# Mixture-of-experts kernel: two rows a token, mixed by TensorE, become one row a token, summed by the scatter

## What was changed

The table of weights is written to DRAM by ScalarE; for each block GpSimd gathers the 128 weights of its rows by a second indirect DMA, and VectorE multiplies them into the gated product. The scatter goes to one row a token and adds (`compute_op=ALU.add`) to what stands there; rows of `acc_d` are cleared during the stage that makes `x1`. The last stage loads `acc_d`, one row a token, and its TensorE mixing is gone; the gate product reads SBUF on VectorE. Padding lanes go to 128 rows of their own, in `h2_d` and `acc_d`. The core of the diff:

```diff
+        def clear_sums(t):
+            for h in range(2):
+                sp.dma_start(acc_d[ds(t * P + h * (PAD_ROWS // 2), PAD_ROWS // 2), :], zero_rows[:]).then_inc(sem("pads_out"), 16)
...
         for t in range(TT):
-            sp.dma_start(yp[t][:], yv[:, t]).then_inc(sem(Y_IN[t][0]), 16)
+            sp.dma_start(acc[:, t, :], acc_d[t * P:(t + 1) * P, :]).then_inc(sem(Y_IN[t][0]), 16)
...
+        def weights_in(g):
+
+            nc.gpsimd.tensor_copy(wi, choice_idx[:, ds(g, 1)]).then_inc(sem("wi_ready"), 1)
+            pool.wait_ge(sem("wi_ready"), g + 1)
+            pool.sem_inc(sem("row_dmas"), 1)
+            nc.gpsimd.indirect_dma_start(w_row, None, weight_d, bass.IndirectOffsetOnAxis(ap=wi, axis=0)).then_inc(sem("w_row_in"), 16)
...
-            nc.gpsimd.indirect_dma_start(y_d, bass.IndirectOffsetOnAxis(ap=si[:, 0:1], axis=0), y_sb[:], None).then_inc(sem("y_out"), 16)
+            nc.gpsimd.indirect_dma_start(acc_d, bass.IndirectOffsetOnAxis(ap=si, axis=0), y_sb[:], None, compute_op=ALU.add).then_inc(sem("y_out"), 16)
...
         with pool.Fori(1, total) as g:
             pool.wait_ge(sem("xgT_done"), g + 2)
             gather_block(g + 2)
+            pool.wait_ge(sem("h_ready"), g + 1)
+            weights_in(g + 1)
             scatter_block(g - 1)
             pool.wait_ge(sem("y_out"), 16 * g)
             pool.sem_inc(sem("y_free"), 1)
...
+        act.wait_ge(sem("pair_weights"), 1)
+        by_choice = weight_d[0:2 * SEQ, :].rearrange("(t p k) a -> p t (k a)", p=P, k=2)
+        act.dma_start(by_choice, pair_w[:], allow_slow_non_contiguous=True).then_inc(sem("weights_out"), 16)
...
-        link(nc.vector.tensor_scalar(gather_idx[:], scatter_idx[:], 1, None, ALU.logical_shift_right))
+        link(nc.vector.tensor_scalar(row_idx[:], choice_idx[:], 1, None, ALU.logical_shift_right))
+        link(nc.vector.tensor_scalar(idx_f[:], idx_f[:], -float(SEQ), None, ALU.add))
+        link(nc.vector.tensor_copy(row_f[:], row_idx[:, 0:MAX_BLOCKS]))
+        link(nc.vector.tensor_tensor(row_f[:], row_f[:], idx_f[:], ALU.max))
+        link(nc.vector.tensor_copy(row_idx[:, 0:MAX_BLOCKS], row_f[:]))
...
         def block_head(g):
             dve.wait_ge(sem("silu_done"), g + 1)
-            nc.vector.tensor_tensor(hg[:], hg[:], PS[1][:], ALU.mult).then_inc(sem("h_ready"), 1)
+            dve.wait_ge(sem("w_row_in"), 16 * (g + 1))
+            nc.vector.scalar_tensor_tensor(hg[:], hg[:], w_row, PS[1][:], ALU.mult, ALU.mult).then_inc(sem("h_ready"), 1)
...
+        def gate_rows(t):
+            dve.wait_ge(sem(Y_IN[t][0]), Y_IN[t][1])
+            nc.vector.tensor_tensor(acc[:, t, :], acc[:, t, :], gt2b[:], ALU.mult).then_inc(sem("gated_rows"), 1)
+
         def add_residual(t):
-            dve.wait_ge(sem("mixed"), t + 1)
...
-        for t in range(TT):
-            pe.wait_ge(sem("mixers"), t + 1)
-            pe.wait_ge(sem(Y_IN[t][0]), Y_IN[t][1])
-            wait(pe, sem("gated_rows"), t - MIXERS + 1)
-            for j in range(2):
-                for k in range(2):
-                    last = nc.tensor.matmul(PS[2 * (t % MIXERS) + j][:], mixers[t % MIXERS][k][:], yp[t][:, k, j * 512:(j + 1) * 512], start=(k == 0), stop=(k == 1))
-            last.then_inc(sem("mixed"), 1)
```

More of the change, by code:

```diff
@@ L43 @@
 FIRST_MOD = 4
-MIXERS = 4
 W_LOADS = 1 + 7 * 16 // 2
@@ L127, in body @@
     x1_d = dram("x1_d", [SEQ, D])
-    h2_d = dram("h2_d", [SEQ + PAD_ROWS // 2, D])
-    y_d = dram("y_d", [2 * SEQ + PAD_ROWS, D])
+    h2_d = dram("h2_d", [SEQ + PAD_ROWS, D])
+    acc_d = dram("acc_d", [SEQ + PAD_ROWS, D])
+    weight_d = dram("weight_d", [2 * SEQ + PAD_ROWS, 1])
     class Plan:
@@ L252, in body @@
     pair_w = tables("pair_w", [P, TT, 2])
-    scatter_idx = tables("scatter_idx", [P, MAX_BLOCKS + 2], I32)
-    gather_idx = tables("gather_idx", [P, MAX_BLOCKS + 2], I32)
+    choice_idx = tables("choice_idx", [P, MAX_BLOCKS + 2], I32)
+    weight_cols = tables("weight_cols", [P, 2])
+    w_row, pad_w = (weight_cols[:, i:i + 1] for i in range(2))
+    row_idx = tables("row_idx", [P, MAX_BLOCKS + 2], I32)
     expert_of = tables("expert_of", [1, MAX_BLOCKS + 1], I32)
@@ L321, in body @@
     idx_f = m6("idx_f", [P, MAX_BLOCKS])
+    row_f = m6("row_f", [P, MAX_BLOCKS])
     m8 = Plan(tables.at)
@@ L331, in body @@
     gi = m8("gi", [P, 1], I32)
-    si = m8("si", [P, 1], I32)
+    at_hand = m8("at_hand", [P, 2], I32)
+    si, wi = (at_hand[:, i:i + 1] for i in range(2))
     dn_hi = m8("dn_hi", [P, KE, D], F32R)
@@ L348, in body @@
     gfb = early("gfb", [P, D])
+    acc = Plan(gu_at)("acc", [P, TT, D])
     m9 = Plan(tables.at)
-    front = (6, 8, 2)
-    yp = [m9(f"yp{t}", [P, 2, D]) for t in range(front[0])]
-    mixers = [[m9(f"mixer{r}{k}", [P, P]) for k in range(2)] for r in range(MIXERS)]
     ssq3 = m9("ssq3", [P, TT])
@@ L356, in body @@
     rstd3 = m9("rstd3", [P, TT])
[L357 to L360, removed]
+    assert m9.at <= gu_at and early.at <= nc.sbuf_usable_end
     bank = [ctx.enter_context(nc.psum_tensor(f"bank{i}", [P, 512], F32)) for i in range(3)]
@@ L651, in _ @@
                 sp.wait_ge(sem("zero_rows"), 1)
-                sp.dma_start(h2_d[SEQ:SEQ + PAD_ROWS // 2, :], zero_rows[:]).then_inc(sem("pads_out"), 16)
+                for at in (SEQ, SEQ + PAD_ROWS // 2):
+                    sp.dma_start(h2_d[at:at + PAD_ROWS // 2, :], zero_rows[:]).then_inc(sem("pads_out"), 16)
+                for t in (TT - 2, TT - 1, TT):
+                    clear_sums(t)
         def tile_out(t, c):
@@ L670, in _ @@
             sp.wait_ge(sem(f"x1_out{c}"), 32 * (TT // 2))
-        sp.wait_ge(sem("pads_out"), 16)
+        sp.wait_ge(sem("pads_out"), 16 * (2 + 2 * (TT + 1)))
         sp.sem_inc(sem("h2_stored"), 1)
@@ L724, in _ @@
             sp.dma_start(t[:], row.broadcast_to([P, D])).then_inc(sem("rows_in"), 16)
-        yv = y_d[0:2 * SEQ, :].rearrange("(t p two) n -> p t two n", p=P, two=2)
         ov = out.rearrange("a (t p) n -> p (a t) n", p=P)
@@ L735, in _ @@
                 sp.wait_ge(sem("out_ready"), t + 1)
-            sp.dma_start(ov[:, t, :], yp[t][:, 0, :]).then_inc(sem("out_stored"), 16)
+            sp.dma_start(ov[:, t, :], acc[:, t, :]).then_inc(sem("out_stored"), 16)
         sp.wait_ge(sem("out_stored"), 16 * TT)
@@ L855, in gather_block @@
         def gather_block(g):
-            nc.gpsimd.tensor_copy(gi[:], gather_idx[:, ds(g, 1)]).then_inc(sem("gi_ready"), 1)
+            nc.gpsimd.tensor_copy(gi[:], row_idx[:, ds(g, 1)]).then_inc(sem("gi_ready"), 1)
             pool.wait_ge(sem("gi_ready"), g + 1)
@@ L859, in gather_block @@
             nc.gpsimd.indirect_dma_start(xg[:], None, h2_d, bass.IndirectOffsetOnAxis(ap=gi[:, 0:1], axis=0)).then_inc(sem("xg_in"), 16)
+        def weights_in(g):
[3 more added lines that the diff above has]
+            nc.gpsimd.indirect_dma_start(w_row, None, weight_d, bass.IndirectOffsetOnAxis(ap=wi, axis=0)).then_inc(sem("w_row_in"), 16)
         def scatter_block(g):
-            nc.gpsimd.tensor_copy(si[:], scatter_idx[:, ds(g, 1)]).then_inc(sem("si_ready"), 1)
+            nc.gpsimd.tensor_copy(si, row_idx[:, ds(g, 1)]).then_inc(sem("si_ready"), 1)
             pool.wait_ge(sem("si_ready"), g + 1)
@@ L865, in scatter_block @@
             pool.sem_inc(sem("row_dmas"), 1)
-            nc.gpsimd.indirect_dma_start(y_d, bass.IndirectOffsetOnAxis(ap=si[:, 0:1], axis=0), y_sb[:], None).then_inc(sem("y_out"), 16)
+            nc.gpsimd.indirect_dma_start(acc_d, bass.IndirectOffsetOnAxis(ap=si, axis=0), y_sb[:], None, compute_op=ALU.add).then_inc(sem("y_out"), 16)
         pool.sem_inc(sem("y_free"), 1)
         gather_block(0)
+        pool.wait_ge(sem("weights_out"), 32)
+        weights_in(0)
         pool.wait_ge(sem("xgT_done"), 1)
@@ L873, in _ @@
         gather_block(2)
+        pool.wait_ge(sem("h_ready"), 1)
+        weights_in(1)
         with pool.Fori(1, total) as g:
@@ L882, in _ @@
         pool.wait_ge(sem("xg_in"), 16 * (total + 2))
+        pool.wait_ge(sem("w_row_in"), 16 * (total + 1))
         pool.sem_inc(sem("experts_done"), 1)
@@ L888, in _ @@
                 pool.wait_ge(sem("normed"), t + 1)
-                nc.gpsimd.tensor_tensor(yp[t][:, 0, :], yp[t][:, 0, :], gfb[:], ALU.mult).then_inc(sem("out_ready"), 1)
+                nc.gpsimd.tensor_tensor(acc[:, t, :], acc[:, t, :], gfb[:], ALU.mult).then_inc(sem("out_ready"), 1)
     @block.scalar
@@ L1151, in _ @@
             nc.scalar.activation(t[:], t[:], ACT.Exp).then_inc(sem("exponentials"), 1)
+        act.wait_ge(sem("pair_weights"), 1)
+        by_choice = weight_d[0:2 * SEQ, :].rearrange("(t p k) a -> p t (k a)", p=P, k=2)
+        act.dma_start(by_choice, pair_w[:], allow_slow_non_contiguous=True).then_inc(sem("weights_out"), 16)
+        act.dma_start(weight_d[2 * SEQ:2 * SEQ + PAD_ROWS, :], pad_w, allow_slow_non_contiguous=True).then_inc(sem("weights_out"), 16)
         def gate_up_high(e, k, slot, count):
@@ L1230, in _ @@
         rows_out(total - 1)
```

(38 more changed lines are left out.)

## The program it belongs to

```python
topw = topw / jnp.sum(topw, axis=-1, keepdims=True) * gw[:, None]      # two weights a token
def expert_block(args):                                                # 128 rows of one expert
    xb, e = args
    return (jax.nn.silu(xb @ w_gate[e]) * (xb @ w_up[e])) @ w_down[e]
y_rows = lax.map(expert_block, (x_rows, blk_e)).reshape(rows, d)
picked = y_rows[dest].reshape(n, TOP_K, d)
out = jnp.einsum('nk,nkd->nd', topw, picked)
x = x + gt2[:, None] * out
return rms_norm(x, g_final)
```

## Baseline

| what | value |
|---|---|
| time, median of 3 | 2881.5 us (2875.05 to 2884.09) |
| profiled execution: its time / its span | 2876.94 us / 2875.2 us |
| TensorE busy | 2672.8 us (93%) |
| VectorE / ScalarE / GpSimd busy | 1681.8 / 1495.9 / 920.2 us |
| bytes moved | 451.93 MB, mean 157 GB/s |
| queue of the indirect DMAs (q0) | 14400 packets, 52.44 MB, 5.0% of 16 engines |
| chain that ended last | PE 78%, DMA 7%, issue 6%, DVE 5%, ACT 3%, POOL 1% |

### One profiled run, no edit

How to read it: one execution, slowest core, us unless ns; L and a number is a source line. 1 busy time by engine, 2 the same in 40 slices (tenths; PEclk the granted TensorE clock), 3 DMA queues, 4 the chain that set the end, 5 groups by cost and what they waited for, 6 DMA issues and landing times.

```text
span 2875.2 us, 44614 instructions
## 1 busy us (share of the span) xinstructions
PE 2672.8 (93%) x13986; PEld 2239.8 (78%) x13987; DVE 1681.8 (58%) x2956; ACT 1495.9 (52%) x2749; POOL 920.2 (32%) x748
## 2 busy tenths in 40 slices
PE   4899999999999978999999799469999999999977
PEld 3888888999888866888887588358788888888853
DVE  6666787555777755454521344567765635375856
ACT  6555767666555543443431222246765635365856
POOL 4455556565222213344433111001111111111215
PEclk8999999999999979999999899679999999999989
DMA  6222222111000024344332544268987846486998
GB/s 256 60 62 67 67 61 67 29 30 30 21 20 14 13 69 138 118 147 130 129 112 75 207 146 156 92 235 326 355 290 270 312 146 233 146 296 245 385 391 339
DMA packets 191113, 451.93 MB, mean 157 GB/s; under 512 B 36110, under 2 KB 86326, under 8 KB 188940
## 3 DMA queue, kind: packets, MB, share of 16 engines
q1 hardware_dynamic: 171980, 389.46, 38.3%
q0 software_dynamic: 14400, 52.44, 5.0%
q10 hardware_dynamic: 4608, 8.39, 0.8%
HBM read 380.01 MB, written 70.21 MB: 157 GB/s over the span
## 4 chain that ended last, share of the span: by engine, by line
PE 78%; DMA 7%; issue 6%; DVE 5%; ACT 3%; SPq 1%; POOL 1%; DVEq 0%; ACTq 0%; POOLq 0%
PE bank L1797 19%; PE bank L2020 13%; PE bank L1904 6%; PE O_ps L1870 5%; PE bank L1948 5%; DMA sb_w_in<-in_w_gate_up 3%; PE S_ps L2031 3%; PE E_ps L2031 3%; PE S_ps L1904 3%; PE E_ps L1904 3%; PE E_ps L1836 2%; PE S_ps L1851 2%; PE S_ps L1853 2%; PE S_ps L1948 2%; PE O_ps L1915 1%
## 5 line engine op out<-in xcount | busy, mean ns | idle before, releaser
L771 POOL TENSOR_TENSOR sb_h_lo<-sb_hT,sb_h_hi 128x512 fp32r<-128x512 f32 x256 | 379.7, 1506 | 487.5 <-ACT sb_h_hi L898 487.5
L2020 PE MATMUL bank<-sb_gu,sb_x_hiT 128*128 (+1 forms) x1568 | 494.7, 397 | 11.8 <-DVE sb_x_loT L1669 8.7
L1797 PE MATMUL bank<-sb_w_hi,sb_h_hi 128*128 128x384 f32 x1024 | 381.5, 373 | 1.0 <-DVE sb_hT L1303 0.9
L2020 PEld LDWEIGHTS bank<-sb_gu,sb_x_hiT 128*128 128x128 f32 x1568 | 293.8, 189 | 75.0 <-issue 11.4
L1797 PE MATMUL bank<-sb_w_hi,sb_h_lo 128*128 128x384 f32 x1024 | 344.0, 336 | 0.0
L1797 PE MATMUL bank<-sb_w_lo,sb_h_hi 128*128 128x384 f32 x1024 | 343.1, 335 | 0.0
L1655 DVE TENSOR_TENSOR sb_gu<-sb_w_in,sb_gu 128x1024 f32 (+1 forms) x256 | 301.1, 1221 | 64.2 <-ACT sb_gu L1156 61.7
L816 POOL TENSOR_TENSOR sb_g_lo<-sb_g_raw,sb_g_hi 128x1408 fp32r<-128x1408 f32 x64 | 212.4, 3340 | 337.0 <-ACT sb_g_hi L1031 337.0
L1156 ACT ACTIVATE sb_gu<-sb_w_in 128x1024 f32 (+1 forms) x256 | 256.6, 1060 | 103.5 <-DMA sb_w_in<-in_w_gate_up 81.6
L2020 PE MATMUL bank<-sb_gu,sb_x_loT 128*128 (+1 forms) x784 | 308.0, 393 | 0.0
L1797 PEld LDWEIGHTS bank<-sb_w_hi,sb_h_hi 128*128 128x128 f32 x1024 | 192.6, 188 | 59.1 <-issue 54.1
(11 more groups left out here) (382 smaller groups left out, 5984.6 us busy)
## 6 DMA issues: line engine op xcount, KB each, us to landing
sb_w_in<-in_w_gate_up SPq DMA_DIRECT2D x256, 512.0 KB, 5.9
sb_w_in<-in_w_expert_down SPq DMA_DIRECT2D x128, 512.0 KB
sb_g_raw<-in_w_gb SPq DMA_DIRECT2D x64, 704.0 KB, 4.0
sb_late_w<-in_w_ada SPq DMA_DIRECT2D x64, 256.0 KB, 2.8
sb_yp<-y_d SPq DMA_DIRECT2D x16, 1024.0 KB, 25.0
sb_w_raw<-in_w_qkv SPq DMA_DIRECT2D x112, 96.0 KB, 2.1
sb_x_round<-in_x SPq DMA_DIRECT2D x4, 2048.0 KB, 17.8
sb_hT<-in_w_ada SPq DMA_DIRECT2D x4, 2048.0 KB, 18.0
```

What stands on the lines that cost most here:

```text
L771: nc.gpsimd.tensor_tensor(h_lo[c][:, ks], tile_src(g, T, ks), h_hi[c][:, ks].bitcast(F32), ALU.subtract).then_inc(sem("h_lo_ready"), 1)
L1797: last = nc.tensor.matmul(bank[c][:, 0:PASS_COLS].rearrange("p (a m) -> p a m", a=1), x[c][:, k, :], w[:, ds(row + k, 1), :], start=(k == ...
L2020: last = nc.tensor.matmul(PS[j][:].rearrange("p (a n) -> p a n", a=1), x[:, k, :], gu[:, ds(gu_row(e, part, k), 1), j * DE:(j + 1) * DE], ...
```

## A guess before measuring

The prediction took TensorE's mixing matmuls to bound the last stage and full DMA engines to limit one-block experts. From 2881.5 us it took 16 off and added 3 (last scatter), 1 (tables) and 17 (loop): about 2886 us, range 2861 to 2914.

## Measured

Change in run time: +1.1%.

The changed kernel takes 2911.88 us (median of 4 runs, 2911.18 to 2912.96) against 2882.8 us before (median of 4 runs): ratio 1.0108, 95% interval 1.0094 to 1.0121. It is 29 us slower.

A forecast was written before the change was run, and what follows sets the result against it.

The forecast's parts named there:

- the sum: Whole kernel: 2881.5 - 16 + 3 + 1 + 17, about 2886 us; chance 0.40 of slower by over 0.3%.
- the last stage: End of kernel: with the mixing matmuls removed from TensorE, about 59 us instead of 75.5, 16 us less.
- the slowest station of a tile: Last stage: GpSimd's product with the final gain, 3.02 us, sets the pace once the mixing matmuls are gone.
- its terms, 44, 4, 5 and 5 us: Last stage: fourteen GpSimd tiles 44 us, halved first load 4, passage through other engines 5, last store 5.
- VectorE's five more operations on the block tables: Before the first gather: five more table operations cost 1 us.
- the expert loop: Blocks where DMA engines are full: some 17 blocks of about 17.5 us, charged 1 us each, 17 us.
- The last scatter: After the experts: adding makes the fully exposed scatter 10 to 11 us instead of 7.39, 3 us more.
- reading the rows back: Expert blocks with full DMA engines: each block's 512 KB read back costs 1.4 us at 384 GB/s.
- the strongest way to the other side: Adding scatter takes no more DMA time than plain; kernel ends at 2868 us; chance of faster by over 0.3%: 0.32.
- the small reads of the weights: Expert blocks with full DMA engines: the 128 small weight reads cost some tenths of a us more.

## Review

### Why the prediction missed by 26 us

The forecast was 2886 us with a range of 2861 to 2914; measured were 2911.9 us. The direction of the sum held, but it had put the kernel 5 us behind the one before (0.2%), and it came 29 us behind (1.1%). That the range held, by 2 us, is luck: the sum counted on a gain in the last stage that turned into a loss, and left out a cost.

**What decides the outcome.** The change made the kernel 29 us slower. Its largest cost is the scatter that adds: with a scatter that only writes the kernel took 2893.3 us, 18.5 us less. The gain that was to pay for it, a shorter last stage, didn't come, because VectorE and GpSimd held each other up where both read SBUF: with the row of gate factors, one of the two operands of VectorE's product, read from PSUM instead, in two halves, the kernel took 2898.0 us, 13.9 us less. Six clearing stores ahead of weight loads cost another 7.4 us (2904.5 us with them put later). With all three edits it took 2869.6 us, below the kernel before, but without the addition.

**The step that failed: the last stage.** The forecast took the slowest station of a tile, GpSimd's product of 3.02 us, as the pace, and let 44 us stand for fourteen of them, 2 us more than they had taken, for a stage of 59 us (its terms, 44, 4, 5 and 5 us, make 58). It measured 80.3 us, 4.52 us a tile: 21 us more than forecast, and 5 us more than before the change. But for those 2 us the step took the two engines for independent. Yet taking the gate product from PSUM to SBUF turned a VectorE instruction that GpSimd didn't disturb (0.69 us for each half, in the middle of a GpSimd product) into one that waits for it: 3.2 to 3.4 us where a GpSimd product was already running and 1.2 us where none was running yet. Most of one tile's work on the two engines thus goes one after the other. Two VectorE instructions of 1.23 us leave 4.52 - 2.46 = 2.06 us a tile. With the gate row in PSUM one such instruction is left, a tile took 3.30 us, and 3.30 - 1.23 = 2.07 us remain: the same part of GpSimd's product that couldn't overlap. Alone, the product takes more than that: a GpSimd subtraction of the same shape took 2.40 us in an earlier stage, where VectorE is busy 42% of the time. The profile before had a hint: GpSimd's 3.02 us are longer than those 2.40 us.

The Trainium skill states this rule, in "SBUF — State Buffer", section "Who interferes with whom": "A DVE instruction with two SBUF inputs contends with a GpSimd instruction that reads SBUF". The trace agrees, on both sides: 3.2 us against 1.2 for VectorE, and 3.30 us a product for GpSimd, which fell to 2.88 us when one of VectorE's two instructions read PSUM. The same section says: "Issue order, not op shape, decides who blocks." The trace agrees here too: a VectorE product that began at 2850.72 us, 0.08 us before GpSimd's, took 1.22 us, and one that began at 2855.14 us, with GpSimd's under way, 3.36 us.

**The term left out: the clears.** The forecast charged nothing for clearing the sums. Of 34 clearing stores 28 were free, inside a stage that TensorE bounds. The six at its start stood ahead of the last four pieces of `w_out`, for which TensorE was waiting: ScalarE's longest wait for a piece grew from 7.3 to 14.4 us, TensorE's behind it from 7.4 to 14.5 us, and the experts began 8.3 us later. VectorE's five more operations on the block tables are about 1 us of this, as forecast (the last stretch of the tables grew by 0.9 us).

**What held: the expert loop and the last scatter.** The forecast charged 17 us, 1 us each for about 17 blocks of 17.5 us where the DMA engines are full; the loop grew by 17.6 us. The trace shows it in the right place. From one block's gated product on VectorE to the next, 20 of the 48 steps take 17.8 us in both kernels. In 19 steps, which had taken 18.3 to 19.9 us, the mean grew from 19.3 to 20.5 us, and with the scatter that only writes it is 19.4 us. The 19 make 23 us, of which some 5 us are made up in the steps right behind and 2 us in the last block. So the forecast had the number of blocks and the price of each a little low, and that the sums agree to 1 us is in part luck. One such cycle took 19.1 us before and 20.1 us after the change. In the chain of the kernel before, two weight loads one expert apart (start us, us, what):

```profile
2729.17 7.04 DMA sb_w_in<-in_w_gate_up
...
2748.25 6.88 DMA sb_w_in<-in_w_gate_up
```

and of the changed kernel:

```profile
2714.60 8.02 DMA sb_w_in<-in_w_gate_up
...
2734.72 7.81 DMA sb_w_in<-in_w_gate_up
```

The load that closes the cycle grew from 7 to 8 us; with the scatter that only writes such loads took 6.2 to 7.2 us. The adding scatter took 1.7 us more of all engines for each block; the forecast had said 1.4 us for reading the rows back. What it named as the strongest way to the other side, an adding scatter that takes no more DMA time than a plain one, is thereby ruled out. It also charged some tenths to the small reads of the weights, and those turned out to be free: without them the kernel took 2910.2 us. The last scatter, forecast 3 us longer, left 3.9 us more between the last matmul and the first load, but only half of this is its own: it took 9.31 us instead of 7.39, below the forecast 10 to 11. The other half is a wait that the forecast didn't have: the scatter before it took 11.17 us, and ScalarE waited for its landing before it overwrote the rows to be scattered.

The Trainium skill, in "Collectives: The Full Stack", section "Stop ④ — SDMA + CCE: where bytes move and the add happens", says of the adder that collectives use in the DMA engines' path that it makes a reduction "read-read-write with the add free in between". The trace agrees that a scatter that adds isn't free: the read and the add together took 1.7 us a block. Whether the add itself is free no run here shows, as none reads twice without adding.

So the sum was short by 21 us for the last stage, by 7 us for the clears and by 1 to 2 us for the rest, 30 us between the two profiled executions. Between the medians it is 26 us, as the profiled execution of before was one of the shorter ones.

### What to carry to other kernels

Before moving an operand of VectorE from PSUM to SBUF, look at whether GpSimd works on SBUF at the same time: the pace of the stage is then not that of the slowest engine but the sum of what the two can't do together (here 4.52 us a tile instead of 3.0). An adding scatter saves a load and a mixing stage at the end, but pays in DMA time in the middle, and that is dear where the DMA engines are full (19.3 to 20.5 us a block) and free where they are not (17.8 us a block in both kernels). Clearing stores belong behind the loads that someone waits for, even when the stage as a whole has DMA time to spare.

### What the runs showed of the hardware that was not expected

The byte counts of the profile don't contain the read of an adding scatter: the queue shows 52.46 MB and 16000 packets, and the whole kernel 371.65 MB read from HBM, with and without the add, and only the queue's share of time differs (7.8% against 5.0%). A falling rate at a full share (384 to 367 GB/s in the fullest part of the loop) was the sign to read.

GpSimd's issue of a scatter took 1.63 us with the add and 0.99 us without (medians of 49). In the loop the chain goes through the weights' loads and not through it; at the last scatter it is part of the 9.31 us.

Where TensorE stood still in the fuller loop, its clock fell for a moment. Two stretches of the changed kernel (PE, PEld, DVE, ACT, POOL busy with counts, clock, DMA share, GB/s):

```profile
2764.00:2768.00 4.00, 2.23 (x11) 1.50 (x10) 3.97 (x5) 4.00 (x6) 1.14 (x2) 0.97 1.02 413
2768.00:2772.00 4.00, 4.00 (x13) 3.13 (x12) 4.00 (x5) 3.59 (x7) 1.01 (x3) 0.60 1.04 406
```

TensorE was busy for 2.23 of 4 us, and in the next 4 us its granted clock averaged 0.60, which is near the lower of its two levels (1.2 of 2.4 GHz). Two sets of 48 gate and up matmuls in the chain show what that cost, the first just after the pause:

```profile
2767.51 12.83 PE bank L2045 x48
...
2787.16 11.20 PE bank L2045 x48
```

12.83 us against 11.20: 1.6 us behind a pause of under 2 us.
